# Reading the decode states with q as the stationary operand, instead of weighting them on ScalarE and VectorE first

### What is the reference?

```python
def step(S, inp):                       # retention_chunkwise; for a decode token the chunk is one token
    qb, kb, vb = inp
    scores = jnp.einsum('bhqd,bhkd->bhqk', qb, kb) * decay_mask
    intra = jnp.einsum('bhqk,bhkv->bhqv', scores, vb)
    cross = jnp.einsum('bhqd,bhdv->bhqv', qb * q_decay, S)
    S_new = chunk_decay * S + jnp.einsum('bhkd,bhkv->bhdv', kb * k_decay, vb)
    return S_new, intra + cross
...
r = r * lax.rsqrt(jnp.mean(r * r, axis=-1, keepdims=True) + NORM_EPS)
r = (jax.nn.silu(g.astype(jnp.float32)) * r.reshape(B, L, RET_VDIM)).astype(xn.dtype)
o_b = jnp.einsum('blv,vd->bld', r, w_b)
merged = jax.nn.sigmoid(ga) * o_a + jax.nn.sigmoid(gb) * o_b
return jnp.einsum('bld,de->ble', merged, w_o), conv_new, ret_new
```

### What does the change do?

The "dot" on ScalarE and VectorE goes away, with its buffer rq and its three semaphores. The step reads the new state itself: for each of the two halves of the state, four matmuls of 128x128 with q as the stationary operand. q lies in a buffer qsm of zeros, token b's column at column b of the b-th block of 32, so that each token again lands in its own row of the bank; a step has eight matmuls in place of four. In the list, step n now stands right behind prep n+1, the spacing of preps is at least 6.5 by the list's own count (6.2 before), and each counts as 1.0 (0.6 before). GpSimd asks for state n+3 behind the store of state n (before: for state n+2 behind the store of state n), once that store has landed and step n has been done.

```diff
--- before.py
+++ after.py
@@ -169,7 +169,7 @@
 PROJ_BANKS = 3
 RS_BANK, TURN_BANK, SUM_BANK = 3, 4, 5
 DEFERRED = (2, 3)
-STEP_EVERY = 6.2
+STEP_EVERY = 6.5
 VALUES_TO_STEP = 18.0
 
 
@@ -203,7 +203,7 @@
             main += [(("taps", g), 0.0), (("ct", g), 0.5)]
     proj(("ga", 0))
     proj(("cb", 1))
-    order, due, held, summed, ends = [], [], [], [], []
+    order, ends = [], []
     now, last, n = 0.0, 0.0, 0
     values_at = {}
     for event, work in main:
@@ -215,24 +215,21 @@
             continue
         if ends:
             order.append(ends.pop(0))
-        if summed:
-            order.append(("step", summed[0]))
-            if summed[0] % NS == NS - 1:
-                ends += [(what, summed[0] // NS) for what in ("rsT", "sqr", "ss")]
-            summed.pop()
-        if held:
-            summed.append(held.pop())
-        if due:
-            order.append(("dot", due[0]))
-            held.append(due.pop())
         if n < H * NS and n // NS in values_at and now - values_at[n // NS] > VALUES_TO_STEP \
                 and now - last >= STEP_EVERY:
             order.append(("prep", n))
-            due.append(n)
+            if n:
+                order.append(("step", n - 1))
             n += 1
             last = now
-            now += 0.6
-    assert n == H * NS and not due and not held and not summed and not ends
+            now += 1.0
+            if n % NS == 1 and n > 1:
+                ends += [(what, n // NS - 1) for what in ("rsT", "sqr", "ss")]
+        elif n == H * NS and now - last >= STEP_EVERY:
+            order.append(("step", n - 1))
+            ends += [(what, H - 1) for what in ("rsT", "sqr", "ss")]
+            n += 1
+    assert n > H * NS and not ends
     order += [("proj", ("ga", 1), j) for j in range(4)]
     for name in ("wa", "gb", "wb"):
         for g in range(2):
@@ -347,9 +344,7 @@
         st = view(14000, 2, DV)
         sq = view(15100, NV, T)
         rinv = view(16160, T)
-        rq = view(16424, 2, DV)
-        one_col = view(21576, 63)
-        qv = view(21640, 2, 2 * NS)
+        qsm = view(16424, 2, 2, NS * 32)
         ks = view(17448, 2, 2 * NS)
         S = [view(17480 + 1024 * n, 2, DV) for n in range(3)]
         vb = [view(20552 + 512 * n, DV) for n in range(2)]
@@ -441,7 +436,6 @@
         S_out = [sem(f"S_out{n}") for n in range(3)]
         vb_in = [sem(f"vb_in{n}") for n in range(2)]
         S_scaled, S_new, S_read = sem("S_scaled"), sem("S_new"), sem("S_read")
-        rq_half, rq_ready, rq_used = sem("rq_half"), sem("rq_ready"), sem("rq_used")
         sq_ready, sq_half, sq_sum = sem("sq_ready"), sem("sq_half"), sem("sq_sum")
         rT_ready, ctok_out, merged_ready = sem("rT_ready"), sem("ctok_out"), sem("merged_ready")
         saved, kept_in, kept_read = sem("saved"), sem("kept_in"), sem("kept_read")
@@ -595,9 +589,7 @@
             pool.memset(stat[:, :], 1.0).then_inc(const_set, 1)
             pool.memset(ones[:, :], 1.0).then_inc(const_set, 1)
             pool.memset(rg[:, :, :, :], 0.0).then_inc(const_set, 1)
-            pool.memset(one_col[:, :], 0.0).then_inc(const_set, 1)
-            pool.wait_ge(const_set, 4)
-            pool.memset(one_col[:, 31:32], 1.0).then_inc(const_set, 1)
+            pool.memset(qsm[:, :, :, :], 0.0).then_inc(const_set, 1)
             pool.memset(xsT[:, :, :], 0.0).then_inc(const_set, 1)
             pool.memset(ones_b[:, :], 1.0).then_inc(const_set, 1)
             pool.memset(hs[:, :], 0.0).then_inc(hs_zero, 1)
@@ -609,7 +601,11 @@
                 h, b = divmod(n, NS)
                 if n >= 3:
                     pool.wait_ge(S_out[n % 3], 16 * (n // 3))
-                    pool.wait_ge(S_read, n - 2)
+                    was_h, was_b = divmod(n - 3, NS)
+                    if was_b == NS - 1:
+                        was_filled(pool, ("rs", was_h))
+                    else:
+                        pool.wait_ge(S_read, (NS - 1) * was_h + was_b + 1)
                 pool.dma_start(S[n % 3], src[b, h].rearrange("(k p) v -> p k v", p=128)).then_inc(S_in[n % 3], 16)
 
             def load_v(n):
@@ -636,8 +632,8 @@
                     .then_inc(S_out[n % 3], 16)
                 if n + 2 < total:
                     load_v(n + 2)
-                if 3 <= n + 2 < total:
-                    load(n + 2)
+                if n + 3 < total:
+                    load(n + 3)
             for n in range(3):
                 pool.wait_ge(S_out[n], 16 * len(range(n, total, 3)))
             pool.memset(pgT[:, T:LP + 32], 0.0).then_inc(pad_zero, 1)
@@ -737,19 +733,6 @@
                     n = which[0]
                     ac.wait_ge(S_in[n % 3], 16 * (n // 3 + 1))
                     ac.activation(S[n % 3], S[n % 3], ACT.Copy, scale=gamma(n // NS)).then_inc(S_scaled, 1)
-                    continue
-                if what == "dot":
-
-                    n = which[0]
-                    h, b = divmod(n, NS)
-                    ac.wait_ge(S_new, n + 1)
-                    if n >= 2:
-                        was_h, was_b = divmod(n - 2, NS)
-                        if was_b == NS - 1:
-                            was_filled(ac, ("rs", was_h))
-                        else:
-                            ac.wait_ge(rq_used, (NS - 1) * was_h + was_b + 1)
-                    ac.activation(rq[:, n % 2, :], S[n % 3][:, 0, :], ACT.Copy, scale=qv[:, h % 2, b:b + 1]).then_inc(rq_half, 1)
                     continue
                 h = which[0]
                 if what == "v":
@@ -1016,7 +999,7 @@
                 v.tensor_scalar(dst, src, 1.0 / D, EPS, ALU.mult, ALU.add).then_inc(out_sem, 1)
 
 
-            v.wait_ge(const_set, 7)
+            v.wait_ge(const_set, 6)
             own(v.memset(stat[:, 15:16], EPS))
             for t in TILE_ORDER:
                 n = ROWS[t]
@@ -1073,15 +1056,6 @@
                                                S[n % 3][:, 0, :], ALU.mult, ALU.add))
                     v.scalar_tensor_tensor(S[n % 3][:, 1, :], vb[n % 2], ks[:, h % 2, NS + b:NS + b + 1],
                                            S[n % 3][:, 1, :], ALU.mult, ALU.add).then_inc(S_new, 1)
-                elif what == "dot":
-
-                    n = which[0]
-                    h, b = divmod(n, NS)
-                    v.wait_ge(rq_half, n + 1)
-                    v.scalar_tensor_tensor(rq[:, n % 2, :], S[n % 3][:, 1, :], qv[:, h % 2, NS + b:NS + b + 1],
-                                           rq[:, n % 2, :], ALU.mult, ALU.add).then_inc(rq_ready, 1)
-                    v.wait_ge(rq_ready, n + 1)
-                    v.sem_inc(S_read, 1)
                 elif what == "step" and which[0] % NS == NS - 1:
 
                     h = which[0] // NS
@@ -1116,7 +1090,7 @@
                     if h >= 2:
                         was_filled(v, ("rs", h - 2))
                     for half in range(2):
-                        own(v.tensor_copy(qv[:, h % 2, NS * half:NS * (half + 1)], qT[:, 2 * (h % 2) + half, LP:T]))
+                        own(v.tensor_copy(qsm[:, h % 2, half, 0:33 * (NS - 1) + 1:33], qT[:, 2 * (h % 2) + half, LP:T]))
                         v.tensor_copy(ks[:, h % 2, NS * half:NS * (half + 1)], kT[:, 2 * (h % 2) + half, LP:T])\
                             .then_inc(qs_ready, 1)
                     v.wait_ge(qs_ready, 2 * (h + 1))
@@ -1548,13 +1522,14 @@
                     h, b = divmod(n, NS)
                     use = ("rs", h)
                     bank = fill(pe, use) if b == 0 else psum[RS_BANK]
-                    pe.wait_ge(const_set, 7)
-                    pe.wait_ge(rq_ready, n + 1)
-                    for j in range(NV):
-                        ins = pe.matmul(bank[32 * j:32 * (j + 1), 0:128], one_col[:, 31 - b:63 - b],
-                                        rq[:, n % 2, 128 * j:128 * (j + 1)], start=b == 0, stop=b == NS - 1)
+                    pe.wait_ge(S_new, n + 1)
+                    for half in range(2):
+                        for j in range(NV):
+                            ins = pe.matmul(bank[32 * j:32 * (j + 1), 0:128], qsm[:, h % 2, half, 32 * b:32 * (b + 1)],
+                                            S[n % 3][:, half, 128 * j:128 * (j + 1)],
+                                            start=b == 0 and half == 0, stop=b == NS - 1 and half == 1)
                     if b < NS - 1:
-                        ins.then_inc(rq_used, 1)
+                        ins.then_inc(S_read, 1)
                     else:
                         fills(ins, use)
                 elif what == "rsT":
```

### What does the profiler show before the change?

How to read it: one execution, slowest core, us unless ns; L and a number is a source line. 1 busy time by engine, 2 the same in 40 slices (tenths; PEclk the granted TensorE clock), 3 DMA queues, 4 the chain that set the end, 5 groups by cost and what they waited for, 6 DMA issues and landing times.

```text
span 1448.4 us, 17783 instructions
## 1 busy us (share of the span) xinstructions
PE 1354.1 (93%) x7223; PEld 696.0 (48%) x7223; DVE 382.7 (26%) x710; ACT 253.6 (18%) x385; POOL 95.4 (7%) x165
## 2 busy tenths in 40 slices
PE   7999999999999999988988989989898898898987
PEld 6667668788887534423323323233232332332323
DVE  3235443642501322211221212212111122121223
ACT  1133333321000421101111101111110111110112
POOL 1022213210000210000000000000000000000000
PEclk9999999999999999999999999999999999999999
DMA  9788878874434489999999999999999999999995
GB/s 370 305 296 285 300 251 331 287 266 168 163 114 172 174 321 427 428 428 428 430 429 429 428 427 430 429 429 428 428 429 429 429 428 428 429 429 429 429 428 242
DMA packets 52757, 518.75 MB, mean 358 GB/s; under 512 B 6271, under 2 KB 6575, under 8 KB 20558
## 3 DMA queue, kind: packets, MB, share of 16 engines
q1 hardware_dynamic: 37850, 468.82, 77.8%
q0 software_dynamic: 12784, 45.34, 9.2%
q10 hardware_dynamic: 2084, 4.04, 0.7%
HBM read 496.55 MB, written 21.67 MB: 358 GB/s over the span
## 4 chain that ended last, share of the span: by engine, by line
DMA 49%; PE 48%; DVE 1%; issue 0%; SPq 0%; ACT 0%; DVEq 0%; ACTq 0%
DMA ring<-in_w_pairs 49%; PE bank L1452 23%; PE bank L1757 11%; PE bank L1495 4%; PE bank L1811 2%; PE bank L1588 2%; PE bank L1554 1%; PE bank L1724 1%; PE bank L1498 1%; PE bank L1532 0%; PE bank L1543 0%; PE bank L1710 0%; PE bank L1627 0%; PE bank L1470 0%; DMA arena<-in_norm 0%
## 5 line engine op out<-in xcount | busy, mean ns | idle before, releaser
L1757 PE MATMUL bank<-ring,arena 128*64 128x512 f32 x2048 | 461.7, 596 | 65.3 <-DMA ring<-in_w_pairs 63.9
L1452 PE MATMUL bank<-arena,ring 128*128 128x264 f32 x1536 | 350.8, 388 | 0.0
L1757 PEld LDWEIGHTS bank<-ring,arena 128*64 128x64 f32 x2048 | 141.2, 137 | 367.8 <-issue 274.2
L1452 PEld LDWEIGHTS bank<-arena,ring 128*128 128x128 f32 x1536 | 290.2, 190 | 54.4 <-issue 6.0
L1811 PE MATMUL bank<-ring,arena 128*64 128x512 f32 x1024 | 228.8, 595 | 10.7 <-DMA ring<-in_w_pairs 10.7
L1811 PEld LDWEIGHTS bank<-ring,arena 128*64 128x64 f32 x1024 | 71.0, 137 | 152.2 <-issue 125.5
L1380 DVE TENSOR_SCALAR arena<-bank 128x512 f32<-128x512 f32 x32 | 22.1, 691 | 235.6 <-PE bank L1757 235.6
L1399 DVE COPY arena<-bank 64x512 f32<-64x512 f32 x32 | 21.9, 683 | 236.5 <-PE bank L1811 236.5
L1370 DVE TENSOR_TENSOR hs<-hs,bank 128x256 f32<-128x256 f32 x16 | 6.7, 421 | 216.2 <-PE bank L1720 216.2
L699 POOL CAST arena<-cst 128x128 bf16 x16 | 4.7, 294 | 890.9 <-PE bank L1798 890.9
L938 ACT ACTIVATE arena<-bank 128x264 f32<-128x264 f32 x16 | 6.2, 391 | 316.6 <-PE bank L1779 316.6
(11 more groups left out here) (233 smaller groups left out, 879.9 us busy)
## 6 DMA issues: line engine op xcount, KB each, us to landing
ring<-in_w_pairs SPq DMA_DIRECT2D x191, 2048.0 KB, 24.4
ring<-in_w_mixer SPq DMA_DIRECT2D x60, 1024.0 KB, 8.4
arena<-in_state_ret POOLq DMA_DIRECT2D x32, 512.0 KB, 7.7
out_ret_sample<-arena POOLq DMA_DIRECT2D x32, 512.0 KB, 5.9
arena<-v_decode POOLq DMA_DIRECT2D x32, 256.0 KB, 6.4
out_ret_prompt<-arena ACTq DMA_DIRECT2D x4, 512.0 KB, 8.1
ring<-in_w_pairs SPq DMA_DIRECT2D x4, 512.0 KB, 22.2
hx<-in_x_prompt SPq DMA_DIRECT2D x2, 512.0 KB, 3.6
```

What stands on the lines that cost most here:

```text
L1452: ins = pe.matmul(bank[:, 0:T], weight(n + k // 4, k % 4)[:, 128 * j:128 * (j + 1)], rhs[:, k, :], start=k == 0, stop=k == KD * groups - 1)
L1757: ins = pe.matmul(out, xgT[:, k, 64 * e:64 * (e + 1)], held(n, 2 * D * (k % W1_KS) + c), start=False, stop=k == KD - 1)
```

### How long did it take before?

| | |
|---|---|
| median of 3 runs | 1450.2 us (1449.94 to 1450.44) |
| profiled execution, its own time | 1450.44 us |
| its span in the trace | 1448.4 us |
| TensorE matmul (PE) busy | 1354.1 us, 93% |
| VectorE (DVE) busy | 382.7 us, 26% |
| ScalarE (ACT) busy | 253.6 us, 18% |
| chain that ended last | DMA 49%, PE 48%, DVE 1% |
| mean granted TensorE clock | 0.999 |

### Did it help?

New time over old: 1.011, so slower.

| | before | after |
|---|---|---|
| median | 1450.32 us (1449.94 to 1451.39) | 1465.49 us (1463.09 to 1467.86) |
| ratio, 95% interval | | 1.011 (1.0091 to 1.0129) |
| profiled execution, its own time | 1450.44 us | 1464.98 us |
| its span | 1448.4 us | 1463.2 us |
| start of the mixer's last product (L1638, now L1613) | 463.85 us | 478.84 us |

The change costs 15.2 us, where 6.5 us were forecast. In the two traces all of it arises in the mixer: the last product of the mixer starts 15.0 us later, and the span is 14.8 us longer. Over all 23 runs on record the changed kernel took 1462.8 to 1472.2 us, with a median of 1466.0 us.

What follows compares the result with a forecast made beforehand. TensorE was taken to bound the mixer, its delay passing in full to the end through the weight stream. Added matmuls of 7.0 us less 0.5 us of wait gave +6.5 us on 1450.2, so 1456.7 us, range 1453.5 to 1460.5 us.

Steps and rivals of the forecast that it cites:

- Where the limit lies: In the mixer: TensorE is the limit, DMA busy 0.40 to 0.43; its delay is passed on to the end in full.
- The price of the added matmuls: In the mixer's 32 steps: four more matmuls each, 0.36 to about 0.58 us a step, 7.0 us added.
- The work taken off ScalarE and VectorE: In the mixer: 23.0 and 24.0 us go, nearly none on the path; TensorE waited 0.5 us for the dot.
- I expect no new wait of weight: In the mixer: step one whole prep behind its state, loads asked for earlier, so no new wait of weight.
- The risk that was named, a late store on GpSimd's queue: On GpSimd's queue: a late store could add a wait; no size given, it widens the range upwards.
- The way to the other side, banks emptied sooner and gaps closed: Between TensorE's groups: lighter ScalarE and VectorE close hidden gaps worth over 7.0 us, about 1447 us; chance of faster 0.05.

### Why was the prediction wrong?

The change made the kernel 15.2 us slower (1450.3 to 1465.5 us, ratio 1.011, 1.0091 to 1.0129); 6.5 us were forecast, with 1460.5 us as the upper end of the range. The main cause of the miss is a new wait of TensorE of 3.2 us with a slower clock behind it, about 6 us together, which the new order of the list made.

- **Where the limit lies: right.** The prediction held that TensorE limits the mixer and that a delay there is passed on to the end through the weight stream. The mixer's last product starts 15.0 us later, and the span is 14.8 us longer.
- **The price of the added matmuls: right.** The four matmuls that a step gained were priced at 7.0 us for all 32 steps. A step went from 0.36 to 0.57 us, and all steps together gained 6.9 us in the trace. With the sum of squares of head 1 back at its old place and the loads of the states asked for as before, steps of eight matmuls took 1459.0 us, and steps of four, which leave the lower half of each state out, 1452.9 us: 6.1 us apart, with 1.1 us more of waits in the shorter one.
- **The work taken off ScalarE and VectorE: right that it is worth next to nothing.** Some 45 us of it went, and TensorE had waited 0.5 us for it. Even with steps of four matmuls, the old place of the sum of squares and the old loads, the kernel without the dots was not faster than the kernel before (1452.9 against 1450.5 us).
- **"I expect no new wait of weight": the step that failed.** It was argued from the places of steps (q read from a state) and preps (the state's update) and from the loads. The same edit of the list moves the end of each head's work, and for head 1 it put ss, the sum of squares over its result, ahead of sc, the scores, of head 3. The two share one bank of PSUM. ScalarE must empty it after ss, but stands at that moment ahead of a v tile until the store of head 2's keys and values has landed (8.2 us). TensorE waited 3.2 us for that bank, and the next matmuls ran at a granted clock of 0.50 and took 2.9 us more. This is the main cause of the miss, 6.1 us by the trace. It was shown both ways: with ss moved back behind sc and nothing else, the changed kernel took 1458.7 us, 9.0 us above the kernel before of the same runs instead of 15.2 us, and the old kernel with ss put ahead of sc took 1456.2 us instead of 1449.8 us.
- **The risk that was named, a late store on GpSimd's queue: there, but not what cost.** The load of state n+3 now stands behind the landing of the store of state n; before, GpSimd asked for state n+2 there. GpSimd's wait for store landings rose from 8.5 to 147.9 us, and the chain that ended last ran through it for some 70 us. TensorE's waits that it could explain are about 1 us. With only the loads asked for as before, the changed kernel took 1462.4 us, with an interval that overlaps the changed kernel's; with ss moved back as well, the old loads made no difference clear of noise (8.5 against 9.0 us above the kernel before). It may be the next limit: with steps of four matmuls and nothing else changed, the kernel took 1462.1 us, 12.3 us above the kernel before, and a step waited 3.3 us for its state.
- **The way to the other side, banks emptied sooner and gaps closed: did not happen.** TensorE had no gaps to close in the mixer (1.0 us of idle time between 60 and 345 us).

The Trainium skill ("TensorE: Matmul & The Clock Gate", Part 1) says that the array's clock is gated to 1.2 GHz when TensorE is idle and is released to 2.4 GHz by activity. The trace of the changed kernel agrees: 0.50 granted behind the pause of 3.2 us, 1.00 again about 6 us later. There the wait cost nearly twice its own length. Not every such pause does: behind 3.3 us, with the loads asked for as before, the clock stayed at 1.00.

What stays open: 2.4 us that are left when the place of ss and the loads are undone and the matmuls halved (2.0 us above the price of the matmuls when they are not halved). With halved matmuls the trace puts 1.5 us of them on longer waits for VectorE, nearly all ahead of ct, the transposes of the convolution's last inputs; which entry of the new list causes that was not tried.

### What carries over to other kernels?

When a program is built from one list that every engine walks in order, an edit to the list moves more than the line it touches: print the list before and after, and for each event that moved ask which shared bank it fills, which engine empties it, and what that engine stands waiting for just then. Price a pause of the limiting engine with a slower clock that may follow it. A long stay of the chain in another engine's DMAs is no cost by itself; the limiting engine's own waits tell what was lost.

### What did the runs show of the hardware?

Pauses of much the same length did not always cost the clock. Behind 3.25 us (the changed kernel) and 3.8 us (the old kernel with ss put early) it fell to 0.50, and behind 3.29 us, in the changed kernel with the loads asked for as before, it stayed at 1.00. In the changed kernel with steps of four matmuls the stretch behind 3.3 us had 0.52, behind 2.8 us 0.56, and behind 1.9 us 1.00.

That goes with the spread of the changed kernel's times. Its 23 runs spread over 9.4 us, and the slower ones are on the whole those with the lower mean clock: 1467.9 to 1472.2 us in the five runs at 0.994 and 0.995, 1462.8 to 1466.0 us in the three at 0.998. The kernel before, at 0.998 to 0.999, spread over 2.1 us in 13 runs. Which pause cost the clock in which run was seen only in the profiled ones.
